# The first cross-attention tile normalised inside the mixers' last steps, queries stored by tile, last gated tile interleaved

### What does this kernel compute?

```python
for l in range(2):
    h = rms_norm(x, norm_mix[l])
    x = x + (hgrn_and_s5(h) if l == 0 else gla(h))
    h = rms_norm(x, norm_cross[l])               # the queries' norm
    mk, mv = split(rms_norm(mem, norm_mem[l]) @ w_kv[l])   # the memory's norm
    x = x + (softmax((h @ w_q[l]) @ mk.T / 16) @ mv) @ w_o[l]   # 4 heads of 256
    h = rms_norm(x, norm_ffn[l])
    x = x + conv_ffn(h)
y = rms_norm(x, norm_final)
```

### What does the change do?

The first tile's squares, their sum, rstd and scaled tile are issued in the last steps of S5 (layer 0) and of GLA (layer 1), in a buffer of their own (`x_h0`). In layer 0 the first four of its query columns are made there too; the memory's norm stays after the barrier, but its input is loaded earlier and the key/value weights are asked for by POOL before it has passed the barrier. In layer 1 the memory's squares, sum and rstd are made in GLA as well, its scaling after the barrier; its input comes by a load during GLA's last tile, into what is later weight slot 1, so these weights are loaded after the memory's scaling. The queries are stored in one buffer a tile instead of one for all. GLA's last tile has its own order on PE: one group of the earlier tile's output projection goes ahead of `pe_Lo(t, 0)`, the other three after the samples' `pe_F`, and the samples' projection moves from before `pe_Lo(t, 1)` to after the last `pe_F`. No units of the sample states are left in that tile.

```diff
+    m_memT = [... for i, a in enumerate((ar.at - 16384, f_wup_at + 8192))]
...
+    x_qa = [ar(f"x_qa{i}", [P, KD, 512], BF16) for i in range(3)]
...
+    x_h0 = nc.alloc_sbuf_tensor_at("s_x_h0", [P, KD, 512], BF16, offset=(ar.at + 31) // 32 * 32)
...
     def x_walk(l, ...):
-        square(0), norm(0), mn(), q(0), square(1), norm(1)
+        if l == 0:
+            square(1), mn(0), q(0, (4, 5)), norm(1), mn(1), mn(2), q(0, (6, 7))
+        else:
+            square(1), mn(2), q(0, (0, 1)), norm(1), q(0, (2, 3, 4, 5, 6, 7))
         mkv(0), q(1), mkv(1), mkv(2), mkv(3), square(2), mkv(4), mkv(5), norm(2)
...
     def pool_x(l):
-        for p in range(l, 4):
-            pool_x_wkv(l, p)
+        if l == 1:
+            pool_x_wkv(l, 2)
+            pool.wait_ge(memn_ok.at(l))
+            pool.flush()
+            pool_x_wkv(l, 1)
+            pool_x_wkv(l, 3)
...
     def act_x_square(l, o):
+        if o == 0:
+            act.wait_ge(s5x_ok.at(0, KD - 1) if l == 0 else C.x_ok.at(1, 3))
+            act.wait_ge(y_ps.at(3, 3) if l == 0 else C.v_ps.at(g_last - 1, NP_ - 1, C.dvc - 1))
...
     def pe_gla():
+        t = g_last - 1
+        pe_La(C, t, 0)
+        pe_La(C, t, 1)
+        pe_r(C, t)
+        pe_unit(C, c_unit(t, 0))
+        pe_r(C, g_last)
+        pe_Lu(C, t, 0)
+        for i in range(1, 5):
+            pe_unit(C, c_unit(t, i))
+        pe_G(C, t - 1, (0,))
+        pe_Lo(C, t, 0)
+        pe_Lu(C, t, 1)
+        pe_F(C, g_last)
+        pe_G(C, t - 1, (1, 2, 3))
+        pe_Lo(C, t, 1)
+        pe_F(C, t)
+        pe_G(C, g_last)
+        pe_G(C, t, (0, 1))
+        pe_x_norm(1, 0, 4)
+        pe_mn(1, 1, 4)
+        pe_G(C, t, (2, 3))
...
     def act_gla():
+        act_x_square(1, 0)
+        act_mn(1, 0)
+        act_x_norm(1, 0)
+        act_mn(1, 1)
...
     def dve_gla():
         dve_G(C, g_last)
         dve_F(C, g_last - 1)
-        dve_G(C, g_last - 1)
+        dve_G(C, g_last - 1, (0, 1))
+        dve_x_norm(1, 0)
+        dve_G(C, g_last - 1, (2, 3))
...
     def pe_s5():
             pe_s5_post(ti)
+            if ti == NU - 1:
+                pe_x_norm(0, 0, 0)
             if ti >= 1:
                 pe_s5_x(ti - 1)
         pe_s5_x(NU - 1)
+        pe_x_q(0, 0, (0, 1, 2, 3), 0)
...
     def act_s5():
+            if ti + 2 == NU:
+                act_x_square(0, 0)
+        act_x_norm(0, 0)
+        act_x_q(0, 0, (0, 1, 2, 3))
...
     def dve_s5():
+        dve_s5_x(NU - 2, range(4))
+        dve_x_norm(0, 0)
+        dve_s5_x(NU - 2, range(4, KD))
         dve_s5_x(NU - 1)
+        dve_x_q(0, 0, (0, 1, 2, 3))
...
     def pool_program():
         pool_s5()
-        fence(pool, 1)
+        arrive(pool)
+        pool_x_wkv_first()
+        passed(pool, 1)
```

More of the change, by code:

```diff
@@ L628, in emit @@
     x_wo = ar("wo", [P, KD, D], BF16)
-    m_memT = nc.alloc_sbuf_tensor_at("s_memT", [P, KD, NMEM], F32, offset=ar.at - 16384)
+    m_memT = [nc.alloc_sbuf_tensor_at(f"s_memT{i}", [P, KD, NMEM], F32, offset=a) for i, a in enumerate((ar.at - 16384, f_wup_at + 8192))]
     x_KT = ar("KT16", [P, KD, NMEM], BF16)
@@ L633, in emit @@
     m_at = (ar.at + 31) // 32 * 32
-    m_memn = ar("memn", [P, KD, NMEM], BF16)
+    m_memn = [ar("memn", [P, KD, NMEM], BF16), nc.alloc_sbuf_tensor_at("s_memn1", [P, KD, NMEM], BF16, offset=m_at - 1024)]
     x_rss = nc.alloc_sbuf_tensor_at("s_x_rss", [P, 256], F32, offset=m_at)
@@ L659, in emit @@
     ar.at = f_wdn_at + 16384
-    x_qa = ar("x_qa", [P, KD, TT], BF16)
-    MR = 7
[L662 to L666, removed]
+    x_qa = [ar(f"x_qa{i}", [P, KD, 512], BF16) for i in range(3)]
+    x_pT = [ar(f"x_pT{i}", [P, 2, 512], BF16) for i in range(2)]
+    x_qs = ar("x_qa4", [P, KD, NS], BF16)
+    x_h0 = nc.alloc_sbuf_tensor_at("s_x_h0", [P, KD, 512], BF16, offset=(ar.at + 31) // 32 * 32)
+    x_qa += [ar("x_qa3", [P, KD, 512], BF16), x_qs]
+    x_rstd = ar("x_rstd", [P, 512], F32)
+    x_pT.append(ar("x_pT2", [P, 2, 512], BF16))
+    x_rs = [ar(f"x_rs{i}", [P, 512], F32) for i in range(2)]
+    m_nm = ar("nm", [P, 2, KD], F32)
+    MR = 7
+    m_st = [nc.alloc_sbuf_tensor_at(f"s_m_st{i}", [P, 512], F32, offset=ar.spot[f"x_pT{i}"] if i < 3 else keep.at + 24576 + 2048 * (i - 3)) for i in range(MR)]
     ld_mem = sg("ld_mem", None)
@@ L708, in x_seqs, with x_walk @@
         return range(sum(x_seq_count[:i]), sum(x_seq_count[:i + 1]))
-    def x_walk(square, norm, q, mn, mkv, score, rest, seq, wo, seq_end, fsquare, fnorm):
-        square(0), norm(0), mn(), q(0), square(1), norm(1)
+    def x_walk(l, square, norm, q, mn, mkv, score, rest, seq, wo, seq_end, fsquare, fnorm):
+        if l == 0:
+            square(1), mn(0), q(0, (4, 5)), norm(1), mn(1), mn(2), q(0, (6, 7))
+        else:
+            square(1), mn(2), q(0, (0, 1)), norm(1), q(0, (2, 3, 4, 5, 6, 7))
         mkv(0), q(1), mkv(1), mkv(2), mkv(3), square(2), mkv(4), mkv(5), norm(2)
@@ L768, in sp_x @@
     def sp_x(l):
-        Y.dma_start(out=m_memT[:], in_=I["memT"].rearrange("k p m -> p k m")).then_inc(*ld_mem.dma(l, 0))
-        Y.dma_start(out=m_nm[:], in_=I["normmem"]).then_inc(*ld_mem.dma(l, "all"))
         for g in range(8):
@@ L785, in sp_x, with act_mn @@
         sp.wait_ge(ld_conv.at(l, "b"))
-    def act_mn(l):
+    def act_mn(l, stage):
+        if stage == 0:
+            if l == 1:
+                act.wait_ge(ss_ok.at(C.nm, g_last - 1))
+            act.wait_ge(ld_mem.at(l, "all"))
+            act(A.activation(m_memn[l][:], m_memT[l][:], AF.Square)).then_inc(*msq_ok.done(l))
+        if stage != 1:
+            return
         functions(LN_EXP)
-        act.wait_ge(ld_mem.at(l, "all"))
-        act.wait_ge(ss_ok.at("x", l, x_order[0]))
-        act(A.activation(x_sq[:, :, :NMEM], m_memT[:], AF.Square)).then_inc(*msq_ok.done(l))
         act.wait_ge(mss_ok.at(l))
@@ L796, in act_mn, with pe_mn, dve_mn @@
         act(A.activation(x_rs[0][:, :NMEM], x_rs[0][:, :NMEM], AF.Exp, scale=-0.5)).then_inc(*rcp_ok.done("m", l))
-    def pe_mn(l):
-        ps = take(("mss", l), turn(3, 8), mrms_ok.at(l))
+    def pe_mn(l, stage, lo=3):
+        if stage != 1:
+            return
+        ps = take(("mss", l), turn(lo, 8), mrms_ok.at(l))
         pe.wait_ge(msq_ok.at(l))
         for k in range(KD):
-            i = pe(T.matmul(ps[:, :NMEM], ones16[:], x_sq[:, k, :NMEM], start=(k == 0), stop=(k == KD - 1)))
+            i = pe(T.matmul(ps[:, :NMEM], ones16[:], m_memn[l][:, k, :], start=(k == 0), stop=(k == KD - 1)))
         i.then_inc(*mss_ok.done(l))
-    def dve_mn(l):
+    def dve_mn(l, stage):
+        if stage != 2:
+            return
         dve.wait_ge(rcp_ok.at("m", l))
         for k in range(KD):
-            i = dve(V.scalar_tensor_tensor(m_memn[:, k, :], m_memT[:, k, :], m_nm[:, l, k:k + 1], x_rs[0][:, :NMEM], ALU.mult, ALU.mult))
+            i = dve(V.scalar_tensor_tensor(m_memn[l][:, k, :], m_memT[l][:, k, :], m_nm[:, l, k:k + 1], x_rs[0][:, :NMEM], ALU.mult, ALU.mult))
         i.then_inc(*memn_ok.done(l))
@@ L818, in pe_mkv @@
                 for k in range(KD):
-                    i = pe(T.matmul(ps[:, 256 * c:256 * c + 256], w[:, k, 128 * (2 * (g % 2) + c):128 * (2 * (g % 2) + c) + 128], m_memn[:, k, :],
+                    i = pe(T.matmul(ps[:, 256 * c:256 * c + 256], w[:, k, 128 * (2 * (g % 2) + c):128 * (2 * (g % 2) + c) + 128], m_memn[l][:, k, :],
                                     start=(k == 0), stop=(k == KD - 1)))
@@ L822, in pe_mkv @@
             for k in range(KD):
-                i = pe(T.matmul(ps[:, :], m_memn[:, k, 128 * (g % 2):128 * (g % 2) + 128], w[:, k, :], start=(k == 0), stop=(k == KD - 1)))
+                i = pe(T.matmul(ps[:, :], m_memn[l][:, k, 128 * (g % 2):128 * (g % 2) + 128], w[:, k, :], start=(k == 0), stop=(k == KD - 1)))
         i.then_inc(*kv_ok.done(l, g))
@@ L838, in dve_mkv, with pe_x_norm @@
         dve(V.tensor_copy(m_st[kv_slot[g]][:], bank("mkv", l, g))).then_inc(*kvo_ok.done(l, g))
-    def pe_x_norm(l, o):
-        norm_pe(("x", l, x_order[o]), tl512[x_order[o]][1], x_sq, turn(3, 8))
+    def pe_x_norm(l, o, lo=3):
+        norm_pe(("x", l, x_order[o]), tl512[x_order[o]][1], x_sq if o else x_h0, turn(lo, 8))
     def act_x_norm(l, o):
@@ L851, in act_x_square @@
         s0, n, smp = tl512[ti]
-        if o == 1:
-            act.wait_ge(mss_ok.at(l))
-        norm_squares(("x", l, ti), ("x", l, x_order[o - 1]) if o else None, n, x_sq, lambda k: x[:, k, s0:s0 + n])
+        if o == 0:
+            act.wait_ge(s5x_ok.at(0, KD - 1) if l == 0 else C.x_ok.at(1, 3))
+            act.wait_ge(y_ps.at(3, 3) if l == 0 else C.v_ps.at(g_last - 1, NP_ - 1, C.dvc - 1))
+        norm_squares(("x", l, ti), ("x", l, x_order[o - 1]) if o else None, n, x_sq if o else x_h0, lambda k: x[:, k, s0:s0 + n])
     def dve_x_norm(l, o):
@@ L858, in dve_x_norm, with pe_x_q @@
         s0, n, smp = tl512[ti]
-        free = [q_ok.at(l, x_order[o - 1], KD - 1)] if o else []
```

(99 more changed lines are left out.)

### What did one profiled run look like?

The page is one execution under the profiler, slowest core; times in us unless marked ns, Lnnn a source line. Parts: engine busy times, 40 slices in busy tenths (PEclk is TensorE's granted clock), DMA queues, the critical chain, the costliest instruction groups (busy, mean ns, idle before and its releaser), DMA issues.

```text
span 2490.9 us, 39033 instructions; the slowest of 8 cores (2480.2 to 2490.9 us)
## 1 busy us (share of the span) xinstructions
PE 2102.4 (84%) x14772; PEld 1138.7 (46%) x14772; DVE 1812.8 (73%) x3258; ACT 1358.6 (55%) x2572; POOL 537.2 (22%) x1205
## 2 busy tenths in 40 slices
PE   3778764668898899999988888895899899999994
PEld 2556532324444344444434565664444344444441
DVE  3566689975444899999994656654435699999996
ACT  3676652253433865666545656553434656655665
POOL 1344320001110221222221232221111212222211
PEclk9888885678999999999997999997999999999996
DMA  9212200126997312330325211206889403302104
GB/s 187 62 51 52 51 5 1 26 39 98 163 117 108 54 16 36 51 52 1 60 48 94 60 51 60 60 18 109 139 126 139 69 1 52 51 9 44 26 1 151
DMA packets 157372, 158.19 MB, mean 64 GB/s; under 512 B 9328, under 2 KB 128512, under 8 KB 157184
## 3 DMA queue, kind: packets, MB, share of 16 engines
q0 software_dynamic: 97296, 101.25, 28.1%
q1 hardware_dynamic: 59888, 54.45, 7.5%
HBM read 228.90 MB, written 28.02 MB: 103 GB/s over the span
## 4 chain that ended last, share of the span: by engine, by line
PE 59%; DVE 20%; ACT 10%; issue 5%; DMA 3%; POOL 2%; DVEq 0%; SPq 0%; POOLq 0%; ACTq 0%
PE bank L487 18%; PE bank L1261 9%; PE bank L506 8%; PE bank L870 5%; PE bank L1022 5%; PE bank L1663 4%; PE bank L1306 3%; DVE s_cc L584 2%; DVE s_x L611 2%; PE bank L334 2%; DVE s_cc L586 2%; DVE s_x_h L342 1%; DVE s_c_S L1401 1%; ACT s_x_sq L316 1%; ACT s_f_sq L316 1%
## 5 line engine op out<-in xcount | busy, mean ns | idle before, releaser
L487 PE MATMUL bank<-s_f_h,s_wup 128*128 128x512 bf16 (+1 forms) x3520 | 638.8, 342 | 16.6 <-DVE s_x L611 14.2
L487 PEld LDWEIGHTS bank<-s_f_h,s_wup 128*128 128x128 bf16 x3520 | 295.3, 98 | 354.2 <-DVE s_x L611 16.8
L553 ACT COPY s_ext<-bank 128x512 f32<-128x512 f32 (+1 forms) x440 | 221.8, 504 | 232.2 <-PE bank L487 232.1
L506 PE MATMUL bank<-s_yb,s_wdn 128*128 128x512 bf16 (+1 forms) x1760 | 331.1, 345 | 20.4 <-ACT s_cc L556 18.8
L556 ACT ACTIVATE s_cc<-bank,s_cb,s_cw 128x512 f32<-128x512 f32 (+1 forms) x440 | 313.0, 713 | 0.0
L584 DVE SCALAR_TENSOR_TENSOR s_cc<-s_ext,s_cw,s_cc 128x512 f32<-128x512 f32 (+1 forms) x440 | 287.0, 652 | 21.0 <-ACT s_cc L556 18.8
L586 DVE SCALAR_TENSOR_TENSOR s_cc<-s_ext,s_cw,s_cc 128x512 f32<-128x512 f32 (+1 forms) x440 | 289.7, 658 | 15.5
L451 POOL COPY s_tail<-s_ext 128x2 f32<-128x2 f32 x352 | 123.6, 351 | 642.5 <-ACT s_ext L553 640.7
L506 PEld LDWEIGHTS bank<-s_yb,s_wdn 128*128 128x128 bf16 x1760 | 148.3, 98 | 194.4 <-ACT s_cc L556 27.2
L611 DVE TENSOR_TENSOR s_x<-s_x,bank 128x512 f32<-128x512 f32 x384 | 233.4, 679 | 0.0
L564 ACT ACTIVATE s_sa<-s_cc 128x512 f32<-128x512 f32 (+1 forms) x220 | 122.2, 556 | 135.6 <-DVE s_cc L586 134.9
(11 more groups left out here) (414 smaller groups left out, 3354.0 us busy)
## 6 DMA issues: line engine op xcount, KB each, us to landing
s_wup<-ffn_up POOLq DMA_DIRECT2D x20, 1024.0 KB, 13.6
s_x_kt<-kTc POOLq DMA_DIRECT2D x32, 512.0 KB, 19.5
s_x_vt<-vc POOLq DMA_DIRECT2D x32, 512.0 KB, 17.2
s_wdn<-ffn_dn POOLq DMA_DIRECT2D x10, 1024.0 KB, 20.2
s_x<-xT SPq DMA_DIRECT2D x8, 1024.0 KB, 27.0
s_wkv<-wkv POOLq DMA_DIRECT2D x8, 1024.0 KB, 22.6
s_c_sl<-st_gla SPq DMA_DIRECT2D x32, 256.0 KB, 3.0
gla_s<-s_c_sl SPq DMA_DIRECT2D x32, 256.0 KB, 2.2
```

The source lines that it names most:

```text
L487: i = pe(T.matmul(ps[:, :n], f_wup[r][:, k, half, 128 * j:128 * j + 128], f_h[ti][:, k, :], start=(k == 0), stop=(k == KD - 1)))
L506: i = pe(T.matmul(ps[:, :n], f_wdn[r][:, j, 128 * oc:128 * oc + 128], f_yb[si % 2][:, j, :n], start=(j == 0), stop=(j == gs - 1)))
L553: act(A.copy(ev[:, :, 2:L + 2], pv)).then_inc(*ext_ok.done(l, si, j, half))
```

### How long did it take before?

| | before |
|---|---|
| median of 3 runs | 2496.4 us (2491.18 to 2502.91) |
| the profiled execution | 2492.74 us |
| its span, slowest core | 2490.9 us |
| PE (TensorE matmul) busy | 2102.4 us (84%) |
| DVE (VectorE) busy | 1812.8 us (73%) |
| ACT (ScalarE) busy | 1358.6 us (55%) |
| chain that ended last, by engine | PE 59%, DVE 20%, ACT 10%, issue 5%, DMA 3%, POOL 2% |
| mean granted TensorE clock, cores 0 to 7 | 0.918 to 0.924 |

### What happened to the run time?

Run time went down by 0.79%.

The kernel takes 2475.22 us (median of 5, 2470.95 to 2477.92) against 2491.18 us (median of 5, 2490.16 to 2502.91) for the kernel before: a ratio of 0.9921, 95% interval 0.9903 to 0.9939. The profiled execution took 2475.0 us, the span of its slowest core is 2473.2 us (2490.9 before), and the mean of the eight cores' spans fell from 2485.5 to 2466.1 us, by 19.4 us.

What follows compares the result with a forecast made beforehand. One serial chain (squares, sum on PE, rstd, scaled tile, then query matmuls) was taken to bound the kernel at both places. Gains of 7 + 8 + 4 + 1 = 20 us gave 2476 us, range 2466 to 2489.

Steps and rivals of the forecast that it cites:

- The first layer: First layer, between mixer and queries: moving the norm chain under the last output projections keeps 7 of PE's 8.9 idle us.
- DVE's exposure: First layer's tail: DVE's 5.39 us for the scaled tile, partly delaying evictions that free PE's banks; second layer's between output groups.
- The second layer's norms: Second layer, between mixer and queries: DVE work between output groups, memory's scaling under queries, keeps 8 of 9.6 idle us.
- The order of the last gated tile: PE's 6.14 us wait before the last output projection: samples' projection moved into it, one group moved earlier, about 4 us.
- The clock: First query matmuls run at a granted clock of 0.57 in their lead-in; a denser lead-in returns about 1 us.
- The rival: Transfers set the pace after the first start and for second-layer slot 1 weights: about 2511 us; chance of slower 0.04.
- Two full exposures of 5.39 us: Part of the rival: DVE's 5.39 us for the scaled tile fully exposed at both places where the change acts.

### Why was the prediction right, and where its terms were off?

The main cause of the measured gain is that the serial chain of the first tile's norm (squares, sum, rstd, scaled tile; in the second layer the memory's too) no longer stands between mixer and queries. With the second layer's norms alone put back behind the barrier, the stretch from the last input projection to the memory's first keys grew by 10.5 us, from 62.8 to 73.3, and the whole span (of a die's four cores in the mean, the median over all undisturbed dies of the runs) by 6.8 us of the 16.1 that the change gained. With the first layer's norm alone put back, the first keys came 6.8 us later and the span grew by 2.6 us. With the last gated tile alone in its old order, the second layer's first keys came 4.6 us later, but the span grew by only 0.8 us (0.3 less to 2.6 more). These three do not add up to 16.1; where the rest lies is not shown. In the two profiled executions the cores' spans fell by 19.4 us in the mean, 4.9 of them up to the first layer's feed-forward part and 14.5 between the second layer's last input projection and its feed-forward part; the rest of the kernel took the same time.

The forecast was 2476 us, 20 us less than 2496.4; measured were 2475.22 us and 0.9921 (0.9903 to 0.9939) of the kernel before, which is 15 to 24 us less. That the two times agree to 1 us is luck in part: the forecast was taken from a median of three runs, 2496.4 us, and the median of five was 2491.18, so that by the medians 16.0 us were gained and not 20.

- **The first layer, 7 us forecast: 6.9 us at the first keys, 4.9 us at the feed-forward part.** The first keys came 84.3 us after S5's first gate matmul before and 77.5 us after it now (8 cores). The gain was made of other parts than forecast: 4.3 us of idle time, not 7, and 2.5 us because the sums of squares now run at a granted clock of 1.00. Later, PE's waits for cached keys were 4.8 us a core against 3.8, which gave some of it back. Two other profiled kernels with the same code in this layer reached 7.7 and 8.1 us at the feed-forward part, so 4.9 is the lowest of three.
- **DVE's exposure, forecast as a delay of the evictions in the first layer: right there, too small in the second.** In the first layer PE waited 2.76 + 3 x 0.31 us for banks that DVE had yet to read while it scaled the tile for 5.38 us. In the second layer the scaling was to be covered by the output groups, and of 9.6 idle us 8 were to go; PE waited 3.83 us at the barrier, as DVE's last additions to x came after its scaling.
- **The second layer's norms, 8 us forecast: 10.2 us.** 24.3 + 15.8 us from the last output projection to the first keys became 15.4 + 14.6 (eight cores). On core 5 the idle time fell by 6.3 us and the lengths of the matmul groups by 3.9 us.
- **The order of the last gated tile, 4 us forecast: 2.5 us where it was forecast**, as the way to the last output projection fell from 35.3 to 32.9 us. The wait before that projection fell only from 6.14 to 4.50 us: the samples' projection fills 3.4 us in the wait, but had taken 2.0 us ahead of it. With the old order alone put back the first keys came 4.6 us later in all; 1.9 of that came behind the start of the projection, where the first 16 query matmuls took 6.2 us at a clock of 0.60 (core 5), and take 3.6 us at 1.00 on five of the changed kernel's eight cores. In the whole span it was 0.8 us.
- **The clock, 1 us forecast: the mis-sized term.** Shorter matmuls gave 2.5 us in the first layer and 3.9 us in the second (core 5), over a third of the 17.1 us that the two layers gained up to their first keys behind the mixers. The sums of squares stood behind an idle time of 5.2 us and ran at 0.50 (first layer); eight matmuls took 3.59 us that now take 1.90. The profile before had shown 0.57 in the stretch that holds these sums, but the forecast priced the low clock for the query matmuls only, which kept their 16 us in the first layer, and booked the sums as work that stays as it is. The idle time was overrated by about as much (15 us were to go, 4.3 + 6.3 went), and so the sum came out near: that too is luck.
- **The rival, transfers that set the pace and make the kernel slower (2511 us): did not occur, but was near in the first layer.** No weights are waited for in either layer, those that now wait for the normalised memory included. Two full exposures of 5.39 us on top of 2496.4 us make 2507; the 4 us more in the rival's time had no source. With the first layer's weights asked for only after the barrier, 21 us later than in the changed kernel and 15 us later than in the kernel before, PE waited 3.2 to 9.3 us for them and the layer took 278.0 us, as before the change (278.3). The forecast had not seen that with the barrier passed later the weights must be asked for ahead of it.

What stays open: why the first 32 projection matmuls and the first 16 queries of the second layer are slow together on three of eight cores, after the same waits of 4.50 and 3.83 us as on the five others; why one build of unchanged code shows a first layer 2 us longer than two others; and why the parts, undone one by one, are worth 10 us of the 16 in the whole span.

### What carries over to other kernels?

When a serial chain of small steps between two dense phases is moved under the first of them, count three things: the idle time, the matmuls inside and right after the chain that ran at the low clock, and the transfers whose request sits behind the same barrier. The last can take the gain away: ask for the second phase's weights as early as its first work has moved. Measure a reordering twice. The length of its own stage, on the same core of both kernels, says what it did; the spans of all cores over many executions say what is left of it in the whole. Here 4.6 us of a stage left 0.8 us, and 10.5 us left 6.8, while the median time of the slowest core could not tell these variants apart.

### What did the runs show of the hardware?

After the same idle time of 3.83 us at a barrier, 16 matmuls of 512 columns took 3.6 us on five of eight cores (granted clock 1.00 on core 5) and about 5.0 us on three. Those three had also taken 6.2 to 6.4 us instead of 4.9 to 5.0 for 32 projection matmuls before the barrier. With only the order of work ahead of that projection different, the 16 took 6.2 to 6.3 us on every core that shows them as one group (0.60 over that stretch on core 5). The length of the last wait alone does not decide the granted clock.

Four loads of 1 MB were waited for nowhere when asked for 47 us after S5's first gate matmul, and cost PE 3.2 to 9.3 us when asked for 21 us later. The DMA engines stood at a share of 1.06 to 1.16 in the stretches after the changed kernel's request: with the engines full, the margin of these loads was less than 21 us.
